# The last two modulation products inside the prompt attention's loop

**Profiler page.** The page is one execution under the profiler, slowest core; times in us unless marked ns, Lnnn a source line. Parts: engine busy times, 40 slices in busy tenths (PEclk is TensorE's granted clock), DMA queues, the critical chain, the costliest instruction groups (busy, mean ns, idle before and its releaser), DMA issues.

```text
span 753.5 us, 11398 instructions
## 1 busy us (share of the span) xinstructions
PE 621.6 (82%) x4436; PEld 382.5 (51%) x4436; DVE 306.7 (41%) x778; ACT 190.2 (25%) x485; POOL 143.8 (19%) x179
## 2 busy tenths in 40 slices
PE   4879999998778999898999997688888787878710
PEld 2455545653466666566658793544444343434300
DVE  2321301212865455665532277244433433243317
ACT  1202000100864445434431153111111111111114
POOL 3030300211102233333100003022222221212140
PEclk9989999999999999999999995799999999999965
DMA  9998768973606699999977075879999999999542
GB/s 310 409 374 312 238 262 295 355 297 117 272 1 231 234 409 387 401 395 404 410 280 314 1 284 193 323 290 413 408 417 416 416 417 416 418 414 414 212 135 87
DMA packets 48591, 233.23 MB, mean 310 GB/s; under 512 B 6436, under 2 KB 6621, under 8 KB 32036
## 3 DMA queue, kind: packets, MB, share of 16 engines
q1 hardware_dynamic: 30226, 145.80, 48.5%
q0 software_dynamic: 15344, 79.96, 27.8%
q10 hardware_dynamic: 2978, 6.88, 2.6%
HBM read 220.51 MB, written 17.87 MB: 316 GB/s over the span
## 4 chain that ended last, share of the span: by engine, by line
PE 49%; DMA 33%; DVE 8%; issue 3%; ACT 3%; POOL 2%; SPq 1%; ACTq 1%; POOLq 0%; DVEq 0%
DMA ring<-w 14%; DMA ring<-cache_moba_k,v_row 11%; PE ps L1901 10%; PE ps L1600 9%; PE ps L1604 6%; PE ps L1707 5%; PE ps L1803 5%; DMA ring<-w_in 4%; PE ps L1910 2%; PE ps L1499 2%; DVE work L1394 2%; PE ps L1727 1%; DMA work<-scr_h 1%; DMA work<-g_out_moba 1%; DMA work<-scr_y,posu 1%
## 5 line engine op out<-in xcount | busy, mean ns | idle before, releaser
L1901 PE MATMUL ps<-ring,work 128*64 128x256 f32 x992 | 123.8, 407 | 19.1 <-DMA ring<-w 15.5
L1901 PEld LDWEIGHTS ps<-ring,work 128*64 128x64 f32 x992 | 75.8, 146 | 58.5 <-issue 28.6
L1600 PE MATMUL ps<-xh,ring 128*128 128x320 f32 x256 | 72.5, 442 | 6.3 <-DMA ring<-w_in 6.3
L1394 DVE TENSOR_SCALAR work<-work 128x128 f32<-128x128 f32 x32 | 15.7, 490 | 143.6 <-ACT work L858 143.6
L1707 PE MATMUL ps<-cst,ring 128*128 128x128 f32 x512 | 62.5, 284 | 10.3 <-DMA ring<-cache_moba_k,v_row 6.2
L1707 PEld LDWEIGHTS ps<-cst,ring 128*128 128x128 f32 x512 | 59.0, 146 | 15.5 <-DMA ring<-cache_moba_k,v_row 7.4
L1600 PEld LDWEIGHTS ps<-xh,ring 128*128 128x128 f32 x256 | 49.0, 194 | 28.1 <-DMA ring<-w_in 6.5
L1910 PE MATMUL ps<-ring,work 128*64 128x512 f32 x248 | 58.7, 593 | 0.7 <-ACT work L862 0.7
L1173 DVE COPY work<-ps 128x512 f32<-128x512 f32 x64 | 44.2, 692 | 26.0 <-PE ps L1707 26.0
L593 POOL DMA_INDIRECT scr_y<-work,y_row x32 | 31.4, 981 | 111.4 <-DVE work L1405 102.4
L751 ACT COPY work<-ps 128x512 f32<-128x512 f32 x64 | 37.2, 590 | 39.2 <-PE ps L1707 39.2
(11 more groups left out here) (368 smaller groups left out, 860.3 us busy)
## 6 DMA issues: line engine op xcount, KB each, us to landing
ring<-w SPq DMA_DIRECT2D x93, 1024.0 KB, 12.3
ring<-w_ada SPq DMA_DIRECT2D x4, 4096.0 KB, 13.5
ring<-w_ada SPq DMA_DIRECT2D x4, 2048.0 KB, 13.5
ring<-w_in SPq DMA_DIRECT2D x2, 4096.0 KB, 34.7
ring<-w_in SPq DMA_DIRECT2D x2, 2048.0 KB, 27.5
ring<-w_out SPq DMA_DIRECT2D x1, 4096.0 KB, 16.4
scr_y<-work POOLq DMA_DIRECT2D x1, 2304.0 KB, 15.4
out<-work ACTq DMA_DIRECT2D x9, 256.0 KB, 6.3
```

The lines of the kernel that those rows point to most:

```text
L1394: steps = [lambda: ts(s, s, 1.0, None, ALU.add), lambda: nc.vector.reciprocal(s, s), lambda: tt(s, s, a, ALU.mult), lambda: tt(hid[:, par, ...
L1600: last = mm(ps[r % 4][:, 0:NT], wv[:, k, col:col + P], hT[:, k, :], start=(k == 0), stop=(k == KC - 1))
L1901: last = mm(o, h_cur[:, par, c, :], w[:, c, f], start=(c == 0), stop=(c == KC - 1))
```

**Timings so far.**

- median of 3 runs: 756.25 us (753.88 to 757.08)
- profiled execution: 755.27 us, span 753.5 us
- TensorE busy: 621.6 us (82%)
- weight loads of TensorE: 382.5 us (51%)
- VectorE busy: 306.7 us (41%)
- ScalarE busy: 190.2 us (25%)
- GpSimd busy: 143.8 us (19%)
- mean granted TensorE clock: 0.936
- DMA: 233.23 MB, mean 310 GB/s
- chain that ended last: TensorE 49%, DMA 33%, VectorE 8% of the span

**Task.**

```python
def ada_modulation(c, w_ada, b_ada):
    m = jnp.einsum('bd,de->be', jax.nn.silu(c), w_ada) + b_ada
    return jnp.split(m[:, None, :], 6, axis=-1)     # shift1, scale1, gate1, shift2, scale2, gate2

h = modulate(rmsnorm(x, g_attn), shift1, scale1)    # h * (1 + scale) + shift
fq, fk, fv, fg, mq, mk, mv = split(h @ w_in)        # widths 3 x 512, 8, 3 x 512
o = concat(fox_attend(...), moba_attend(...))       # prompt: 256 queries; sample: 8 queries, 1024 cached rows
x = x + gate1 * (merge_groups(o) @ w_out)
h2 = modulate(rmsnorm(x, g_ffn), shift2, scale2)
x = x + gate2 * hier_moe(h2)
```

**Patch.** The products of parts 4 and 5 move from between the projection rounds into iterations p = 3 and p = 4 of the prompt attention's loop, each behind `prompt_pv(p - 2)`, where they share banks 6 and 7 with the values' product. Their eviction moves with them. Their transposes, now into bank 3, and the additions of the bias follow after the loop, ahead of `turn_keys(0)`. The rows get their own places, silu(c) its own tile, and the waits that went by the old order are replaced.

```diff
--- before.py
+++ after.py
@@ -223,7 +223,7 @@
         tab = region(18368, D + NS)
 
         x_tok = region(10240, 3 * D).rearrange("p (t d) -> p t d", t=3)
-        ada_row = [region(12800 + 256 * i, 256) for i in range(2)]
+        ada_row = [region(at, 256) for at in (12800, 13056, 12800, 13056, 17408, 17664)]
         az, ez = work[0:H, 13312:13312 + NT], work[0:H, 8192:8192 + NT]
         f_cum = az[:, 0:NP]
         c_row = work[0:NSEQ, 0:D]
@@ -247,7 +247,7 @@
 
         small = sb("small", [P, 640])
         c_sig = small[:, 480:480 + KC * NSEQ]
-        silu_cT = small[:, 560:560 + KC * NSEQ].rearrange("p (k s) -> p k s", k=KC)
+        silu_cT = sb("silu_cT", [P, KC * NSEQ])[:].rearrange("p (k s) -> p k s", k=KC)
         p_half = sb("p_half", [P, 224])
         stat = p_half[:, 128:]
         gate4, tie4, gate_bias = stat[:, 0:4], stat[:, 4:8], stat[:, 8:12]
@@ -374,6 +374,7 @@
             return (x_tok2, h_tok)[r // 6][0:n, t, 512 * hf:512 * hf + 512], ps[4 + r % 4][0:n, :]
 
 
+        LATE_ADA = {3: 4, 4: 5}
         ADA_SLOT = [1, 2, 0, 0, 0, 1]
         ADA_FREE = [1, 1, 2, 3, 4, 3]
         ADA_IN = [2, 1, 2, 3, 4, 5]
@@ -636,9 +637,11 @@
                 nc.scalar.activation(sq1[:, k, :], xT[:, k, :], ACT.Square).then_inc(S["sq_done"], 1)
             def ada_evac(m):
                 act.wait_ge(ring_free[ADA_SLOT[m]], ADA_FREE[m])
-                if m >= 2:
+                if m in (2, 3):
                     act.wait_ge(S["mod_tp"], m - 1)
-                nc.scalar.copy(ada_row[m % 2], ps[6 + m % 2][:, 0:256]).then_inc(S["ada_row"], 1)
+                if m == 4:
+                    act.wait_ge(S["tab_rows"], 3)
+                nc.scalar.copy(ada_row[m], ps[6 + m % 2][:, 0:256]).then_inc(S["ada_row"], 1)
 
             act.wait_ge(S["var_done"], 1)
             nc.scalar.activation(rstd[:], rstd[:], ACT.Sqrt).then_inc(S["sqrt_done"], 1)
@@ -703,10 +706,8 @@
             ada_evac(3)
             proj_round(14)
             set_queries(0).then_inc(S["q_set"], 1)
-            ada_evac(4)
             proj_round(16)
             proj_round(18)
-            ada_evac(5)
             proj_round(20)
             act.wait_ge(S["proj_v"], 11)
             act.wait_ge(S["proj_a"], 11)
@@ -730,6 +731,8 @@
                 for n in (2 * p, 2 * p + 1):
                     if p < 8:
                         prompt_exp(n)
+                if p in LATE_ADA:
+                    ada_evac(LATE_ADA[p])
                 for n in (2 * p - 2, 2 * p - 1):
                     if p >= 1:
                         prompt_turned(n)
@@ -771,6 +774,7 @@
 
             def prompt_squares(g):
                 act.wait_ge(S["pr_out"], 8)
+                act.wait_ge(S["mod_tp"], 6)
                 if g:
                     act.wait_ge(S["ossq"], g)
                 for j in range(PC):
@@ -992,8 +996,9 @@
 
             def mod_add(m):
                 v.wait_ge(S["mod_tp"], m + 1)
+                bank = ps[3 if m >= 4 else 4]
                 tt(modT[:, KC * m:KC * m + KC, :].rearrange("p (s h) q -> p h s q", h=2),
-                   ps[4][:, 0:256].rearrange("p (h s q) -> p h s q", h=2, s=4)[:, :, :, 0:NSEQ],
+                   bank[:, 0:256].rearrange("p (h s q) -> p h s q", h=2, s=4)[:, :, :, 0:NSEQ],
                    parT[:, KC * m:KC * m + KC].rearrange("p (s h) -> p h s", h=2).unsqueeze(3)
                    .broadcast_to([P, 2, 4, NSEQ]), ALU.add).then_inc(S["mod_ev"], 1)
 
@@ -1097,9 +1102,6 @@
                     ALU.subtract))
             link(tt(fox_tab, const("causal").unsqueeze(1).broadcast_to([P, H, NP]), fox_tab, ALU.subtract))
             proj_round(17)
-            mod_add(4)
-            v.wait_ge(S["mod_ev"], 5)
-            mod_gain(MOD_SCALE2, 56)
             proj_round(19)
 
             v.wait_ge(S["near_in"], 16 * H)
@@ -1116,7 +1118,6 @@
             nc.vector.tensor_copy(tab[0:64, D:], ps[4][0:64, 256:256 + NS]).then_inc(S["tab_rows"], 1)
             v.wait_ge(S["out_fox"], 16 * 8)
             key_rows(3)
-            mod_add(5)
             key_rows(4)
             proj_round(21)
             key_rows(5)
@@ -1215,6 +1216,10 @@
                         nc.vector.tensor_copy(oT[rows, 4 * g:4 * g + 4, NP + NQ * p:NP + NQ * p + NQ],
                                               o[rows, g, :, g, r, :]).then_inc(S["o_done"], 1)
 
+            for m in (4, 5):
+                mod_add(m)
+            v.wait_ge(S["mod_ev"], 6)
+            mod_gain(MOD_SCALE2, 56)
             turned_keys(0)
             pair_bias(0)
             for p in range(NB):
@@ -1487,8 +1492,10 @@
                     pe.wait_ge(S["ada_half"], 16)
                 else:
                     pe.wait_ge(ring_in[ADA_SLOT[m]], 16 * ADA_IN[m])
-                if m >= 2:
+                if m in (2, 3):
                     pe.wait_ge(S["ada_row"], m - 1)
+                if m >= 4:
+                    pe.wait_ge(S["pr_out"], m - 3)
                 if m == 3:
                     pe.wait_ge(S["t5_ev"], 3)
                 wv = slot[ADA_SLOT[m]].rearrange("p (k e) -> p k e", k=KC)
@@ -1508,10 +1515,8 @@
                     pe.wait_ge(S["fg_v"], 1)
                 if m == 3:
                     pe.wait_ge(S["lf_ev"], 1)
-                if m == 5:
-                    pe.wait_ge(S["tab_rows"], 3)
                 for hf in range(2):
-                    last = tp(ps[4][:, hf * P:(hf + 1) * P], ada_row[m % 2][:, hf * P:(hf + 1) * P], ident)
+                    last = tp(ps[3 if m >= 4 else 4][:, hf * P:(hf + 1) * P], ada_row[m][:, hf * P:(hf + 1) * P], ident)
                 last.then_inc(S["mod_tp"], 1)
 
             pe.wait_ge(par_in, 16 * 5)
@@ -1540,9 +1545,11 @@
                 elif r < 3:
                     pe.wait_ge(S["ktok_ev"], r)
                 elif r == 3:
-                    pe.wait_ge(S["ada_row"], 5)
+                    pe.wait_ge(S["ada_row"], 4)
+                    pe.wait_ge(S["proj_a"], 10)
+                    pe.wait_ge(S["proj_v"], 9)
                 elif r == 4:
-                    pe.wait_ge(S["mod_ev"], 6)
+                    pe.wait_ge(S["tab_rows"], 3)
                 else:
                     pe.wait_ge(S["ktok_ev"], 4)
                 for c in range(PC):
@@ -1574,11 +1581,11 @@
 
             def table_rows():
                 pe.wait_ge(S["lf_ev"], 1)
-                pe.wait_ge(S["mod_ev"], 5)
+                pe.wait_ge(S["mod_ev"], 4)
                 mm(ps[4][0:64, 256:256 + NS], lft_rep,
                    const("neg_prefix", NS), start=True, stop=True)
                 pe.wait_ge(S["suf_done"], 1)
-                pe.wait_ge(S["ada_row"], 6)
+                pe.wait_ge(S["ada_row"], 4)
                 for q in range(2):
                     for t in range(4):
                         last = tp(ps[5 + 2 * q][0:64, t * P:(t + 1) * P],
@@ -1628,17 +1635,13 @@
             proj_round(14)
             ada_tp(3)
             proj_round(15)
-            ada_mm(4)
             proj_round(16)
             proj_round(17)
-            ada_tp(4)
             proj_round(18)
-            ada_mm(5)
             proj_round(19)
             table_rows()
             key_rows(3)
             proj_round(20)
-            ada_tp(5)
             key_rows(4)
             proj_round(21)
             key_rows(5)
@@ -1670,6 +1673,8 @@
                 pe.wait_ge(S["pr_pt"], 2 * p + 2)
                 if p >= 2:
                     pe.wait_ge(S["pr_out"], p - 1)
+                if p in (2, 3):
+                    pe.wait_ge(S["ada_row"], p + 3)
                 o, g = ps[6 + p % 2], p // 4
                 for (q0, q1), t, at in (((0, P), 0, 0), ((P, NP), 0, P), ((P, NP), 1, NP)):
                     for r in range(2):
@@ -1687,6 +1692,8 @@
                     prompt_scores(p + 1)
                 if p >= 2:
                     prompt_pv(p - 2)
+                if p in (3, 4):
+                    ada_mm(p + 1)
                 if 1 <= p < 9:
                     prompt_transpose(2 * p - 2)
                     prompt_transpose(2 * p - 1)
@@ -1773,6 +1780,8 @@
             pe.wait_ge(S["pick_set"], 1)
             pe.wait_ge(S["tab_rows"], 4)
             mm(ps[2][:, 64:68], pick_b[0], tab_sum, start=True, stop=True).then_inc(S["cb_mm"], 1)
+            for m in (4, 5):
+                ada_tp(m)
             pe.wait_ge(S["q_set"], 2)
             turn_keys(0)
             pe.wait_ge(S["cb_done"], 1)
```

**After the run.** The edit cost 0.99% of the run time.

| | before | after |
|---|---|---|
| median of 10 executions (lowest to highest) | 756.1 us (753.72 to 757.08) | 762.52 us (760.76 to 767.04) |
| ratio | 1 | 1.0099, 95% interval 1.0078 to 1.0121 |
| profiled execution, span | 755.27, 753.5 us | 761.61, 759.7 us |
| mean granted TensorE clock | 0.936 | 0.926 |

The change made the kernel 1.0% slower.

What follows compares the result with a forecast made beforehand. Took TensorE as the bound where the two multiplications stood between projection rounds. Terms -7.8 + 5 + 1 = -1.8 us at turn_keys(0), with 0.3 us for the second keys, gave -1.5 us on 756.25: 754.7 us, range 750.5 to 758.8.

Steps and rivals of the forecast that it cites:

- the projection ends 7.8 us earlier: Projection rounds: taking out two multiplications, last transposes and eviction saves 7.1 + 0.5 + 0.2 = 7.8 us.
- the prompt loop grows by 5: Prompt loop at p = 3 and 4: 7.1 us of matmuls return, some 2 us hide, growth about 5 us.
- the late transposes take 1: Ahead of turn_keys(0): transposes one behind the other, with a VectorE addition between, add about 1 us.
- the gathers of the cache, now late, cost 0.3: Second keys, issued about 225 us, queue a few microseconds behind late gathers, mostly during TensorE's waits for VectorE: 0.3 us.
- the gathers would begin at about 196 us: Cache gathers: first keys at about 196 us, two sets of values at about 201, 31 us of transfer, done near 229.
- 2 us of them hide in TensorE's idle time: Prompt loop: TensorE has 1.7 us idle in ten, so some 2 us of the 7.1 us of matmuls hide.
- The 13 us of loop: Prompt loop: from p = 3 to its end are about 13 us, at 1.7 us of TensorE idle in ten.
- 1.8 us earlier: At turn_keys(0): net of projection, loop growth and late transposes, -7.8 + 5 + 1 = -1.8 us.
- The way to slower that was named: Gathers end after 235 us, second keys and everything behind come 5 us later, loop hides no multiplications: 761 us.
- The full queues after 286 us: From 286 us the DMA queues are full (share 0.99) and carry the shift through unchanged.

**Why the prediction was wrong.**

The forecast was 754.7 us with a range of 750.5 to 758.8; the kernel took 762.52, where the kernel before took 756.1. It was the sum of four terms: the projection ends 7.8 us earlier, the prompt loop grows by 5, the late transposes take 1, and the gathers of the cache, now late, cost 0.3.

The main cause of the measured outcome is a wait that the sum did not contain. The gathers of the cache write into the slots in which the weights of the moved products lie, and these are now free only inside the prompt loop. The twelve first gathers therefore are issued inside the loop, from 195.41 to 210.52 us, and a 1 us clearing, of the tile into which ScalarE copies the sample's queries in the sixth iteration, stands behind them in GpSimd's program. It began at 210.53 us, when the last of them ended, and not sooner, though what it waits for had been done long before: put ahead of the gathers it ran at 182.17. The Trainium skill, "GPSIMD Engine Reference", section "When to use GPSIMD", says that cores of GpSimd itself generate the descriptors of DMAs issued there. The trace agrees: the issues are 0.94 us spans on GpSimd, and the clearing started when the last of them ended. ScalarE waited 5.98 us for it, TensorE 7.38 us for ScalarE where it had waited 1.31. With the clearing put ahead of the gathers and nothing else altered, the changed kernel took 753.86 us, beside 756.98 for the kernel before in the same set of runs; with the clearing alone made late, and products and gathers in their old places, the old kernel took 761.43. With the gathers alone made late it took 763.39 with the clearing behind them and 756.43 with the clearing ahead.

Point by point:

- That taking the products and transposes out would end the projection 7.8 us earlier was right: 8.45 us.
- That the gathers would begin at about 196 us, those of the values at 201, and all be done near 229 was right: 195.41, 200.89, and the DMA share fell from 0.76 in 226 to 229 us to 0.03 in the next three.
- That the loop would grow by 5 us for 7.1 us of products, as 2 us of them hide in TensorE's idle time, and that 1 us would be added by the late transposes, was right in kind. With the wait taken away, the stretch from the loop's first scores to its seventh iteration's last transposes grew by 6.1 us (24.30 to 30.39), so only 1 us hid, and the late transposes with the addition between them took 1.3. The 13 us of loop over which the forecast spread the idle time were in none of its rows; in the trace before, 18.7 us lie between the place of the first product and the loop's end. Another 2.2 us were not foreseen: matmuls at half the clock near the loop's end (1.40 and 1.55 us for a values' product of 0.88). Without the wait these terms give 1.1 us later at the first turning of the keys (`turn_keys(0)`) where 1.8 us earlier was forecast.
- The step that failed is the one from late gathers to their cost. It priced them as bytes in a queue (31 us of transfer, 0.3 us of delay) and not as 15.1 us of GpSimd's program, behind which something waits that others need. In the changed kernel this put 6.1 us of extra TensorE idle time into the loop (7.38 us for 1.31), and about 1.3 us more went to the clock at its lower level behind it: 20.21 us from the seventh iteration's last transposes to `turn_keys(0)`, against 12.85 with the wait taken away. Instead of 1.8 us earlier, `turn_keys(0)` began 8.36 us later by the chain of waits; 6.8 us of that were left at the output projection and 6.2 in the span.
- The way to slower that was named gave nearly the right time, 761 us, by the wrong mechanism. It let the second keys queue behind the late gathers. They were issued at 233.01, after those had drained, and late gathers by themselves cost nothing that the times can show: 0.9988 of the time before (0.9957 to 1.0018) with the clearing ahead of them. That 761 us came near 762.52 is luck.

The full queues after 286 us did carry the shift, as forecast, though with the wrong sign and not whole. What stays open: with the wait gone the change is 0.2 to 0.65% faster than the kernel before, while in its one trace `turn_keys(0)` begins 1.1 us later than before, the output projection 0.3 us earlier, and the span is 0.3 us shorter. So 1.4 us come back between these two points, and 1.5 of the 8.3 do in the changed kernel; what gives them back isn't shown. The rest of the gain these two traces can't show: the one of the kernel before is of an execution of 755.27 us, below its median, and the other of one of 754.98, above its median.

**What to carry to other kernels.**

When a change moves the moment at which a buffer comes free, list what the engine that refills it has to do behind the refill in its own program, and when others want it; an indirect DMA issued on GpSimd is engine time (0.94 us for 1 MB here) as well as bytes. Small set-up work that has no tie to the transfers belongs ahead of them, if what it waits for itself is done by then. In the changed kernel it was: the clearing waits for keys and values to be written out, and could run at 182.17 us, with the first gather at 195. In the kernel before the first gather is issued at 144.67 us, and the clearing, put ahead of gathers that were made late, ran at 192.06: there it would hold them up. Here two moved lines turned a loss of 1.0% into a gain of 0.4%.

**What was not expected of the hardware.**

TensorE's granted clock at the loop's end fell at other places than the wait explains. In the kernel before, with the DMA queues empty there, windows of three microseconds (columns as above: bounds, length, busy us of TensorE, its weight loads, VectorE, ScalarE and GpSimd, granted clock, DMA share, GB/s) read:

```profile
214.00:217.00 3.00, 1.76 (x20) 1.35 (x22) 1.43 (x6) 1.56 (x5) 0.00 (x0) 1.00 0.00 0
217.00:220.00 3.00, 1.24 (x16) 1.03 (x17) 1.62 (x4) 0.45 (x2) 0.00 (x0) 1.00 0.01 3
220.00:223.00 3.00, 3.00 (x17) 3.00 (x16) 0.80 (x2) 1.17 (x2) 0.00 (x0) 0.51 0.02 5
```

The same kernel with its first gathers put off into the loop and the clearing ahead of them, so with no wait of ScalarE and with full queues:

```profile
214.00:217.00 3.00, 2.43 (x16) 1.91 (x16) 1.91 (x9) 1.69 (x6) 0.00 (x0) 0.50 1.02 429
217.00:220.00 3.00, 2.43 (x16) 1.70 (x14) 0.42 (x1) 1.18 (x4) 0.00 (x0) 0.50 1.01 426
...
223.00:226.00 3.00, 2.87 (x14) 2.90 (x15) 0.63 (x2) 0.59 (x1) 0.00 (x0) 0.50 1.02 423
```

0.50 is the 1.2 GHz level. It fell some 6 us earlier and stayed low for about 13 us, until some 3 us after `turn_keys(0)` had begun to keep TensorE busy without a gap (its window from 226 to 229 us has 0.81); before, it was low for 3 to 4. The matmuls in these stretches are the same ones, longer at the lower clock (1.55 us for a values' product of 0.88). In the kernel with only the clearing late and empty queues, the clock fell in the gap and was back at 1.00 from 223 us, after about 7 us; in the changed kernel, with a like gap and full queues, it was low for about 20. Full queues alone do not keep it low: in the changed kernel with the clearing ahead it was 1.00 from 217 to 220 us at a DMA share of 1.01, after 0.50 from 211 to 214. Whether the full queues have a part in this, or only the lengths and moments of the gaps, was not tried.
